# An encoder layer on 8 cores: opening tiles in whole transfers, four GLA output tiles ahead of the last key job, expert numbers in halves

## The chip, the cores and the metric

The kernel runs on all 8 cores of one Trainium2 chip as one program with different data per core. There is no traffic between the cores: each computes the output of 64 of the 512 tokens and loads all weights that it needs itself. The metric is the device time of the slowest core in microseconds (us).

## What is computed

One encoder layer, in float32. The reference, cut to its frame:

```python
h = x + hybrid_mixer(rms_norm(x, norm1_g), w_in, ..., w_out)      # 4 GLA heads ++ 16 dilated attention heads, then w_out
x = h + peer_ffn(rms_norm(h, norm2_g), w_q, sub_keys, expert_u, expert_v)
out = rms_norm(x, final_norm_g)

def peer_ffn(h, w_q, sub_keys, expert_u, expert_v):               # 8 heads, 128 x 128 experts, top 16 per head
    q = einsum('td,de->te', x, w_q).reshape(T, 8, 2, 128)
    s = einsum('thcd,hckd->thck', q, sub_keys)
    sc, si = top_k(s, 16)
    top_sc, top_ci = top_k(sc[:, :, 0, :, None] + sc[:, :, 1, None, :], 16)
    experts = i1 * 128 + i2
    a = gelu(einsum('td,thkd->thk', x, expert_u[experts]))
    return einsum('thk,thkd->td', softmax(top_sc) * a, expert_v[experts])
```

The last part fetches, for each of 64 tokens and 8 heads, 16 rows of `expert_u` and 16 of `expert_v`, 8 KB each: 134 MB per core.

## The kernel before

**Tiles.** All weights come in tiles of 1 MB (128 partitions x 2048 float32). The list `ORDER` (L56) names 85 of them in the order in which TensorE takes them; tile m below is entry m. The norm's input, transposed, comes in four more loads of the same size (`x_t`, "x 0" to "x 3"). `LOADS` (L77) is the order of the loads: x 0, w 0, w 1, x 1, w 2, x 2, w 3, x 3, then tiles 4, 5 and so on. SyncE (L400) issues them in that order and waits before each until its buffer is free (`place_free`, L379).

**Buffers.** `PLACES` (L172) gives each load a place: a ring of 7 (`ring`), so that load n takes the place of load n-7, until the late places join: 11 more in the space of `act` (here `late`) and of `w_parts` (`ring_more`), each from the end of one of the `ab` tiles on (`FREE_AFTER`, `ADDED`, L156 to L158). The place of a tile that is split (below) is free when VectorE has made its low part; that of another tile when TensorE is done with it.

**Splits.** av, gate, gk, ak, ab and xt tiles are multiplied in float32r as a high and a low part: ScalarE copies the high part (`split`, L477), VectorE subtracts for the low part (`rest`, L1147), TensorE does three products. `w_hi` and `w_lo` hold two tiles each. The features x are split in the same way, times the norm's gain in `const` (`features_hi` L562, `features_lo` L1250), and their squares are summed (`squares` L559, `add_squares` L1239). Tiles gq, gr, aq, gv, og, oa and q are multiplied as they come: 4 matmuls of 512 columns on the core's own 64 tokens (L765, L776, L787).

**Opening.** x 0 and w 0 come in four column quarters each (8 transfers of 256 KB, L405 and L406, interleaved, each row 2 KB), with a semaphore per quarter; ScalarE and VectorE work through them a quarter of x and a quarter of w in turn (L569, L1255). ScalarE's queue first loads the whole table `const` (166 KB, L565) and waits for it. TensorE runs 26 matmuls on ones, then `row_tile` of tile 0. GpSimd loads the gate tables (L430 to L433, 1.2 MB) after the low parts of w 0.

**The middle.** An attention pair a (two heads) goes through pair_a (logits), bias and maximum on VectorE, the exponential on ScalarE, pair_b (probabilities transposed), count_probs on VectorE, two additions on GpSimd, pair_c (values), `values` on VectorE. Pairs 0 to 3 have their keys from the four ak tiles (48 matmuls each), pairs 4 to 7 from the four ab tiles, which together hold the keys of the last four ("the last key job", `four_columns_tile`, L708). An output tile og or oa multiplies 128 rows of w_out by the GLA or attention output; og 0 to 3 need GLA value block 0, og 4 to 7 block 1, oa a needs pair a. In `before` (L799) and `after` (L887) it is written by hand what a tile waits for and which pair steps stand behind it. The order around the change is

```python
ORDER = (... + ["ak", "ak", "oa", "ak", "oa"] + ["ab", "oa", "ab", "ab", "ab"]
         + ["oa", "og", "og", "og", "og", "oa", "og", "oa", "og", "oa", "og", "og", "oa"] + ["q"] * 16)
```

The first "ak" here is tile 46, the first "ab" tile 51, the first "q" tile 69, and GpSimd loads the sub-keys (1 MB) after the third ab tile.

**Routing and gathers.** When four q tiles are done (heads 2b and 2b+1), `route(b)` on VectorE (L1296) finds the top 16 of each half key, of their 256 sums, and from these the 16 expert numbers per partition: `sixteen` (L1271) takes 8, removes them, takes 8 more; then the numbers are decoded (L1309 to L1319) and s_experts rises by one. GpSimd (L461) issues one indirect transfer of 1 MB per (head pair, rank): 16 u gathers, then v and u in turn, 128 in all. VectorE reduces each u gather against the features (L1547, `ring` and others), TensorE adds each v gather into the output (L1126). route(0) and route(1) come before the first dot, route(2) and route(3) between dots.

## Time and profile before

| | us |
|---|---|
| median of 3 runs | 796.73 (796.52 to 797.53) |
| the profiled execution, its own time | 794.4 |
| its span on the slowest core, core 2 | 792.5 |
| spans of the 8 cores | 784.4 to 792.5 |
| DMA, whole span | 231.84 MB, mean 293 GB/s |
| TensorE busy, VectorE busy | 578.9, 358.8 |

The sum of a prediction is made in the profiled execution, whose own time is 1.9 us above its span and 2.3 us below the median. All rows are of core 2 where nothing else is said. A queue named q1 is SyncE's, q0 is GpSimd's. Gathers are 1 MB like the weight tiles.

### The profile page before, as it was taken

The page shows a single profiled execution, that of the slowest core. Times are in us where ns is not written, and L with a number is a line of the kernel's source. Part 1 is how long each engine was busy: PE and PEld are TensorE (multiplying, and loading weights), DVE is VectorE, ACT ScalarE, POOL GpSimd, SP SyncE. Part 2 cuts the span into 40 slices and gives each one's busy share as a digit, 9 for nine tenths or more (in the row PEclk, how much of TensorE's full clock was granted, in tenths as well). Part 3 has the DMA queues.
Part 4 walks back from the last instruction along what each step waited for, and adds up shares of the span by engine and source line. Part 5 has one row for each costly group of instructions (what it writes and reads, how often), then busy time and mean ns, then how long its engine had stood idle before and what let it go on. Part 6 is the DMA issues. An engine that isn't in the chain of part 4 may idle for free.

```text
span 792.5 us, 6810 instructions; the slowest of 8 cores (784.4 to 792.5 us)
## 1 busy us (share of the span) xinstructions
PE 578.9 (73%) x2678; PEld 313.1 (40%) x2678; DVE 358.8 (45%) x577; ACT 141.9 (18%) x186; POOL 200.0 (25%) x171
## 2 busy tenths in 40 slices
PE   7799999999999999999820446554545545555665
PEld 7587666686787879445310111110101111111111
DVE  2784767353123451544799833334333343343100
ACT  3746474322033220103010100000000000000100
POOL 0110011000000000101548364444443444454200
PEclk9899999999999999999955775657575766565899
DMA  7994845988888349999999999999999999999995
GB/s 146 338 328 162 265 160 166 311 270 290 256 266 279 115 131 313 332 339 341 331 310 332 340 340 331 342 333 336 333 335 334 332 344 336 335 336 341 332 342 198
DMA packets 33298, 231.84 MB, mean 293 GB/s; under 512 B 3745, under 2 KB 3889, under 8 KB 5617
## 3 DMA queue, kind: packets, MB, share of 16 engines
q0 software_dynamic: 19152, 137.37, 51.4%
q1 hardware_dynamic: 13970, 93.86, 36.9%
q8 instruction: 21, 0.34, 0.2%
q10 hardware_dynamic: 144, 0.17, 0.1%
q14 instruction: 11, 0.09, 0.1%
HBM read 230.86 MB, written 0.52 MB: 292 GB/s over the span
## 4 chain that ended last, share of the span: by engine, by line
PE 44%; DMA 42%; DVE 5%; issue 4%; POOL 2%; ACT 2%; SPq 1%; DVEq 0%; POOLq 0%; ACTq 0%
DMA late<-peer_v,vbuf 35%; PE psum L765 7%; DMA ring_more<-peer_v,vbuf 6%; PE psum L787 3%; PE psum L703 3%; PE psum L1126 3%; PE psum L737 3%; PE psum L705 3%; PE psum L704 3%; PE psum L738 3%; PE psum L739 3%; PE psum L776 2%; DMA ring<-weights 2%; PE psum L720 1%; PE psum L721 1%
## 5 line engine op out<-in xcount | busy, mean ns | idle before, releaser
L1126 PE MATMUL psum<-late 128*64 128x512 f32 x232 | 90.5, 925 | 67.8 <-DMA late<-peer_v,vbuf 67.8
L1547 DVE SCALAR_TENSOR_TENSOR ring<-ring,late 128x2048 f32<-128x2048 f32 x37 | 84.5, 2293 | 114.8 <-DMA ring<-peer_u,vbuf 114.8
L1126 PE MATMUL psum<-ring_more,late 128*64 128x512 f32 x128 | 48.5, 902 | 77.8 <-DVE late L1555 47.1
L1126 PE MATMUL psum<-ring,late 128*64 128x512 f32 x152 | 55.1, 864 | 42.2 <-DMA ring<-peer_v,vbuf 42.2
L1147 DVE TENSOR_TENSOR w_parts<-ring,w_parts 128x2048 fp32r<-128x2048 f32 x23 | 53.0, 2305 | 55.6 <-ACT w_parts L477 55.5
L1126 PEld LDWEIGHTS psum<-late 128*64 128x64 f32 x232 | 19.6, 188 | 139.6 <-DMA late<-peer_v,vbuf 109.2
L465 POOL DMA_INDIRECT late<-peer_v,vbuf x29 | 53.6, 1847 | 71.8 <-PE psum L1126 67.9
L669 ACT ACTIVATE vbuf<-vbuf 128x16 f32<-128x16 f32 x4 | 0.9, 216 | 313.7 <-DVE ring_more L1547 313.7
L1547 DVE SCALAR_TENSOR_TENSOR ring_more<-ring_more,late 128x2048 f32<-128x2048 f32 x16 | 36.7, 2291 | 44.5 <-DMA ring_more<-peer_u,vbuf 44.5
L1126 PEld LDWEIGHTS psum<-ring_more,late 128*64 128x64 f32 x128 | 10.7, 188 | 115.9 <-DVE late L1555 53.4
L477 ACT CAST w_parts<-ring 128x2048 fp32r<-128x2048 f32 x24 | 45.6, 1900 | 35.8 <-PE psum L722 14.4
L703 PE MATMUL psum<-act,w_parts 128*128 128x512 f32 (+1 forms) x128 | 49.1, 383 | 0.0
L737 PE MATMUL psum<-w_parts,act 128*128 128x512 f32 x96 | 40.1, 417 | 10.1 <-DVE w_parts L1259 4.3
L705 PE MATMUL psum<-act,w_parts 128*128 128x512 f32 (+1 forms) x128 | 46.5, 364 | 0.0
L704 PE MATMUL psum<-act,w_parts 128*128 128x512 f32 (+1 forms) x128 | 46.4, 363 | 0.0
L1126 PEld LDWEIGHTS psum<-ring,late 128*64 128x64 f32 x152 | 12.0, 177 | 84.6 <-DMA ring<-peer_v,vbuf 67.1
L465 POOL DMA_INDIRECT ring<-peer_u,vbuf x37 | 41.4, 1120 | 14.3 <-issue 10.7
L739 PE MATMUL psum<-w_parts,act 128*128 128x512 f32 x96 | 39.0, 407 | 0.0
L738 PE MATMUL psum<-w_parts,act 128*128 128x512 f32 x96 | 39.0, 406 | 0.0
L465 POOL DMA_INDIRECT ring<-peer_v,vbuf x19 | 29.8, 1566 | 34.9 <-PE psum L1126 32.5
L465 POOL DMA_INDIRECT ring_more<-peer_v,vbuf x16 | 25.6, 1600 | 43.0 <-PE psum L1126 29.2
L765 PE MATMUL psum<-ring,own_x 128*64 128x512 f32 x160 | 36.3, 598 | 0.0
(243 smaller groups left out, 929.3 us busy)
## 6 DMA issues: line engine op xcount, KB each, us to landing
ring<-weights SPq DMA_DIRECT2D x64, 1024.0 KB, 10.4
late<-weights SPq DMA_DIRECT2D x10, 1024.0 KB, 21.2
ring_more<-weights SPq DMA_DIRECT2D x5, 1024.0 KB, 26.2
ring<-x_tok SPq DMA_DIRECT2D x4, 1024.0 KB, 11.7
ring<-x_t SPq DMA_DIRECT2D x3, 1024.0 KB, 20.2
ring<-x_t SPq DMA_DIRECT2D x4, 256.0 KB, 9.4
ring<-weights SPq DMA_DIRECT2D x4, 256.0 KB, 10.2
ring<-gate_w SPq DMA_DIRECT2D x1, 1024.0 KB, 22.7
```

The source lines that it names most:

```text
L465: pool.indirect_dma_start(buffer(n), None, peer_u if what == "u" else peer_v, bass.IndirectOffsetOnAxis(experts[:, r:r + 1], 0)).then_inc( ...
L477: nc.scalar.copy(w_hi[:, w % 2], buffer(n)).then_inc(s_w_hi, 1)
L703: nc.tensor.matmul(o, hi[:, k], act_hi[:, k, 0:tokens], start=(k == 0), stop=False)
L704: nc.tensor.matmul(o, lo[:, k], act_hi[:, k, 0:tokens], start=False, stop=False)
L705: last = nc.tensor.matmul(o, hi[:, k], act_lo[:, k, 0:tokens], start=False, stop=(k == KD - 1))
L737: nc.tensor.matmul(psum[:, s], x_hi, hi[:, i], start=(k == 0), stop=False)
L738: nc.tensor.matmul(psum[:, s], x_hi, lo[:, i], start=False, stop=False)
L739: last = nc.tensor.matmul(psum[:, s], x_lo, hi[:, i], start=False, stop=(k == KD - 1))
L765: last = nc.tensor.matmul(psum[OWN * half:OWN * (half + 1), bank], tokens(QUARTER * features + i), tile_in[:, i], start=(first and i < 2), ...
L1126: last = nc.tensor.matmul(psum[OWN * e:OWN * (e + 1), H_BANKS[i]], spread[:, b % 2, k], v_rows[:, BLOCK * c:BLOCK * (c + 1)], start=False, ...
L1147: nc.vector.tensor_tensor(w_lo[:, w % 2], buffer(turn_of(m)), w_hi[:, w % 2].bitcast(F32), ALU.subtract).then_inc(s_w_lo, 1)
L1547: nc.vector.scalar_tensor_tensor(out=row, in0=row, scalar=1.0, in1=n2, op0=ALU.mult, op1=ALU.mult, accum_out=dots[:, r:r + 1]).then_inc(s_ ...
```

## The change

1. The opening: x 0 and w 0 are two whole transfers of 1 MB with 8 KB rows, the first two of SyncE's loop. The table comes in three parts: the 16 columns of the first norm's gain alone in front (s_gain_table), the other 316 columns in two transfers which ScalarE issues after the high part of w 0. ScalarE makes the high parts of all four quarters of x 0, then those of w 0; VectorE the low parts in the same order. GpSimd's gate tables wait for the second `squares` instead of the low parts of w 0.
2. `ORDER`: og 0 to og 3 stand among the ak tiles and behind the last, oa 2 too; the four ab tiles follow one another; 9 output tiles instead of 13 stand between the last ab tile and the q tiles. The steps of pair 3 are all done before the first ab tile, which takes the banks 6, 7, 5 and 4, each after a wait of its own. pair_b(4) and pair_c(4) wait until the keys have left their bank. The first late place is now taken by tile 65 instead of tile 61.
3. `route`: the first 8 of the 256 sums are found and decoded (`expert_ids`), s_experts rises; then they are removed and the other 8 are found and decoded. A gather of rank r waits for s_experts of r // 8.

```diff
-         + ["ak", "ak", "oa", "ak", "oa"] + ["ab", "oa", "ab", "ab", "ab"]
-         + ["oa", "og", "og", "og", "og", "oa", "og", "oa", "og", "oa", "og", "og", "oa"] + ["q"] * 16)
+         + ["ak", "og", "ak", "og", "oa", "ak", "og", "oa", "oa", "og"] + ["ab"] * 4
+         + ["oa", "og", "og", "og", "og", "oa", "oa", "oa", "oa"] + ["q"] * 16)
...
-AB_BANKS = (6, 0, 1, 4)
+AB_BANKS = (6, 7, 5, 4)
...
-            for i in range(QUARTER):
-                c = slice(BLOCK * i, BLOCK * (i + 1))
-                sp.dma_start(buffer(0)[:, c], x_t[0, :, c]).then_inc(s_x_part[i], 16)
-                sp.dma_start(buffer(1)[:, c], weights[0, :, c]).then_inc(s_w_part[i], 16)
-            for n in range(2, FIRST_GATHER):
+            for n in range(FIRST_GATHER):
...
-            pool.wait_ge(s_first_lo, QUARTER)
+            pool.wait_ge(s_x_square, 2)
...
-                pool.wait_ge(s_experts, r // TOPK + 1)
+                pool.wait_ge(s_experts, r // EIGHT + 1)
...
-            eng.dma_start(const[:, :], table).then_inc(s_table, 16)
+            eng.dma_start(const[:, C_N1:C_N2], table[:, C_N1:C_N2]).then_inc(s_gain_table, 16)
             eng.wait_ge(s_ones, 1)
             nc.scalar.activation(a_r, ones[:, 0:1], ACT.Copy)
-            eng.wait_ge(s_table, 16)
+            eng.wait_ge(s_gain_table, 16)
+            landed(eng, turn_of_features(0))
             for i in range(QUARTER):
-                eng.wait_ge(s_x_part[i], 16)
                 features_hi(i)
-                eng.wait_ge(s_w_part[i], 16)
+            landed(eng, turn_of(0))
+            for i in range(QUARTER):
                 c = slice(BLOCK * i, BLOCK * (i + 1))
                 nc.scalar.copy(w_hi[:, 0, c], buffer(turn_of(0))[:, c]).then_inc(s_first_hi, 1)
+            for c in (slice(0, C_N1), slice(C_N2, NCONST)):
+                eng.dma_start(const[:, c], table[:, c]).then_inc(s_table, 16)
             squares(0)
...
-                    for j in (3, 1, 2, 0):
+                    for j in (3, 0, 1, 2):
...
-                        if k == 0 and j == 3:
-                            pe.wait_ge(s_ak_taken, ALONE)
-                        elif k == 0 and j == 0:
-                            pe.wait_ge(s_biased, ALONE)
+                        if k == 0:
+                            pe.wait_ge((s_biased, s_counted, s_y_att, s_ak_taken)[j], ALONE)
...
+            def expert_ids(b, c):
+
+                c8 = slice(EIGHT * c, EIGHT * (c + 1))
...
+                nc.vector.tensor_copy(experts[:, TOPK * b + EIGHT * c:TOPK * b + EIGHT * (c + 1)], expert_f[:, c8]).then_inc(s_experts, 1)
...
-                sixteen((pair_sum, pair_cut, top, place))
...
+                for c in range(2):
+                    values = pair_cut if c else pair_sum
+                    c8 = slice(EIGHT * c, EIGHT * (c + 1))
+                    if c:
+                        apart()
+                        link(nc.vector.match_replace(pair_cut, top[:, 0:EIGHT], pair_sum, LOW))
+                    apart()
+                    link(nc.vector.max(top[:, c8], values))
+                    apart()
+                    link(nc.vector.max_index(place[:, c8], top[:, c8], values))
+                    expert_ids(b, c)
```

**ScalarE at the start of the program**, before (L562 is a quarter of x 0 high, L574 a quarter of w 0 high, L559 the squares, L477 the high part of w 1):

```order
L565 DMA const<-table 128x332
L567 ACT_TABLE_LOAD
L567 ACTIVATE work<-ones 128x1 [waits s_ones]
L562 ACTIVATE act<-ring,const 128x512 [waits s_x_part0,s_table]
L574 CAST w_parts<-ring 128x512 [waits s_w_part0]
L562 ACTIVATE act<-ring,const 128x512 [waits s_x_part1]
L574 CAST w_parts<-ring 128x512 [waits s_w_part1]
```

and of the change:

```order
L561 DMA const<-table 128x16
L563 ACT_TABLE_LOAD
L563 ACTIVATE work<-ones 128x1 [waits s_ones]
L558 ACTIVATE act<-ring,const 128x512 [waits s_raw0,s_gain_table]
L558 ACTIVATE act<-ring,const 128x512 x3
L571 CAST w_parts<-ring 128x512 [waits s_raw1]
L571 CAST w_parts<-ring 128x512 x3
L573 DMA const<-table 128x256
L573 DMA const<-table 128x60
L555 ACTIVATE work<-ring 128x2048
L473 CAST w_parts<-ring 128x2048 [waits s_raw2]
```

The first activation waits for one whole x transfer and a small table; two issues of the table's rest stand ahead of the squares and of the high part of w 1.

**TensorE from the end of the last ak tile to the first ab tile**, before (L787 is an output tile, L1001 pair_a, L720 to L722 the ab tile):

```order
L705 MATMUL psum<-act,w_parts 128x384
L787 MATMUL psum<-ring,own_x 64x512 [waits s_raw5,s_y_gained]
L787 MATMUL psum<-ring,own_x 64x512 x3
L1001 MATMUL psum<-work 128x384 [waits s_biased,s_ak_taken]
L720 MATMUL psum<-act,w_parts 128x384 [waits s_ak_taken,s_v_rows,s_w_lo]
L721 MATMUL psum<-act,w_parts 128x384
```

and of the change (L784 is the output tile, L998 pair_a, L1007 pair_b):

```order
L704 MATMUL psum<-act,w_parts 128x384
L784 MATMUL psum<-ring,y_gla 64x512 [waits s_raw0]
L784 MATMUL psum<-ring,y_gla 64x512 x3
L998 MATMUL psum<-work 128x384 [waits s_biased,s_ak_taken]
L784 MATMUL psum<-ring,own_x 64x512 [waits s_raw1,s_y_gained]
L784 MATMUL psum<-ring,own_x 64x512 x3
L784 MATMUL psum<-ring,own_x 64x512 [waits s_raw2,s_y_gained]
L784 MATMUL psum<-ring,own_x 64x512 x3
L1007 MATMUL psum<-const,work 128x128 [waits s_counted,s_probs]
L1007 MATMUL psum<-const,work 128x128 x2
L784 MATMUL psum<-ring,y_gla 64x512 [waits s_raw3]
L784 MATMUL psum<-ring,y_gla 64x512 x3
```

Four output tiles with all steps of pair 3 stand where one stood; pair_c(3) follows them, and then the first ab tile, which holds no step of pair 3 any more. Two more og tiles stand behind the ak tiles before.

## Rows read from the trace of the kernel before

**Rows 1.** The page's 40 slices of 19.8 us: busy tenths of the 16 DMA engines.
```profile
DMA  7994845988888349999999999999999999999995
```

**Rows 2.** Windows by stage of core 2, from and to, length, engines, clock, DMA share, GB/s.
```profile
core 2: us, PE busy (x) PEld busy (x) DVE busy (x) ACT busy (x) POOL busy (x), PEclk, DMA share, GB/s
260.00:270.00 10.00, 9.50 (x61) 7.13 (x60) 4.74 (x8) 0.77 (x1) 0.91 (x2) 1.00 0.01 2
...
290.00:295.00 5.00, 5.00 (x27) 3.37 (x26) 2.13 (x5) 1.90 (x1) 0.00 (x0) 1.00 0.02 7
295.00:370.00 75.00, 73.01 (x488) 46.18 (x488) 28.93 (x81) 11.21 (x18) 3.29 (x7) 1.00 0.99 327
...
385.00:783.00 398.00, 205.71 (x566) 47.92 (x566) 173.20 (x226) 10.44 (x21) 170.62 (x118) 0.67 0.99 334
783.00:792.50 9.50, 3.59 (x18) 1.15 (x14) 1.73 (x4) 1.58 (x5) 0.00 (x0) 0.94 0.17 63
```

**Rows 3.** Timeline of the opening (start us, us, engine, line): ScalarE, VectorE, TensorE.
```profile
9.33 0.72 ACT L562 ACTIVATE act<-ring,const 128x512 fp32r<-128x512 f32 x1 [6.58 <-DMA const<-table]
...
20.49 0.62 ACT L574 CAST w_parts<-ring 128x512 fp32r<-128x512 f32 x1 [2.63 <-DMA ring<-weights]
21.02 1.91 ACT L559 ACTIVATE work<-ring 128x2048 f32<-128x2048 f32 x1
23.42 1.91 ACT L477 CAST w_parts<-ring 128x2048 fp32r<-128x2048 f32 x1 [0.50 <-DMA ring<-weights]
...
25.43 2.29 DVE L1147 TENSOR_TENSOR w_parts<-ring,w_parts 128x2048 fp32r<-128x2048 f32 x1 [0.52 <-ACT w_parts L477]
...
28.53 0.76 PE L737 MATMUL psum<-w_parts,act 128*128 128x512 f32 x1 [4.23 <-DVE act L1250]
```

**Rows 4.** Windows of the opening on core 2, and last one of core 3, its neighbour.
```profile
0.00:9.00 9.00, 7.86 (x48) 7.86 (x49) 0.17 (x1) 1.49 (x2) 0.20 (x4) 1.00 0.61 57
9.00:12.00 3.00, 0.68 (x7) 0.49 (x5) 0.86 (x2) 1.39 (x3) 0.00 (x0) 1.00 0.98 274
12.00:21.00 9.00, 8.00 (x27) 6.13 (x27) 4.13 (x6) 3.79 (x6) 0.00 (x0) 0.81 0.93 217
...
12.00:21.00 9.00, 8.85 (x32) 7.07 (x33) 4.28 (x8) 5.03 (x7) 0.96 (x2) 0.81 0.99 281
```

**Rows 5.** Window at the second weight tile, core 2.
```profile
28.50:33.50 5.00, 4.97 (x12) 3.94 (x13) 4.09 (x6) 4.47 (x4) 0.00 (x0) 0.50 1.02 351
```

**Rows 6.** Timeline of SyncE's issues from the release of ring places to the late buffers.
```profile
293.40 1.04 SPq L416 DMA_DIRECT2D ring<-weights  x2
294.50 2.11 SPq L416 DMA_DIRECT2D late<-weights  x2
```

**Rows 7.** The chain of waits, 266 to 280 us, two output tiles: start us, us, what.
```profile
266.28 1.87 PE psum L787 x8
...
279.23 1.87 PE psum L787 x8
```

**Rows 8.** DMA queues, 376 to 377 us, then 385 to 390 us: packets, MB, share.
```profile
q0 software_dynamic: 6, 0.05, 18.1%
...
q1 hardware_dynamic: 39, 0.20, 11.7%
```

**Rows 9.** Timeline of GpSimd: the first gather.
```profile
372.36 0.99 POOL L465 DMA_INDIRECT ring_more<-peer_u,vbuf  x1 [36.22 <-DVE vbuf L1319]
```

**Rows 10.** Timeline of VectorE in the first routing.
```profile
367.12 0.41 DVE L1281 MATCH_REPLACE8 own_x<-vbuf,own_x 128x256 f32<-128x256 f32 x1
...
367.85 0.41 DVE L1289 MAX8 vbuf<-own_x 128x8 f32<-128x256 f32 x1
...
368.48 0.42 DVE L1293 FIND_INDEX8 vbuf<-vbuf,own_x 128x8 uint32<-128x256 f32 x1
...
370.25 0.69 DVE L1316 TENSOR_TENSOR vbuf<-vbuf 128x512 f32<-128x512 f32 x1
...
371.90 0.17 DVE L1319 CAST vbuf<-vbuf 128x16 uint32<-128x16 f32 x1
```

More of the change, by code:

```diff
@@ L88 @@
 EARLY_DOTS = 4
+EIGHT = TOPK // 2
 ROUNDS = HEAD_BLOCKS * TOPK
@@ L130, in bank_of @@
     if m in M_AK:
-        return (3, 1, 4, 1)[M_AK.index(m)]
+        return (3, 2, 4, 4)[M_AK.index(m)]
     return 4
@@ L185, in uses @@
 def uses(n):
-    first = FIRST_GATHER if n >= FIRST_GATHER else 2
+    first = FIRST_GATHER if n >= FIRST_GATHER else 0
     return sum(place_of(i) == place_of(n) for i in range(first, n + 1))
@@ L326, in layer @@
         s_gather = [sem(f"s_gather{n}") for n in range(FIRST_ONCE)]
-        s_x_part, s_w_part = [[sem(f"{name}{i}") for i in range(QUARTER)] for name in ("s_x_part", "s_w_part")]
-        s_first_hi, s_first_lo = sem("s_first_hi"), sem("s_first_lo")
+        s_first_hi, s_first_lo, s_gain_table = sem("s_first_hi"), sem("s_first_lo"), sem("s_gain_table")
         s_w_hi, s_w_lo, s_tile_done = sem("s_w_hi"), sem("s_w_lo"), sem("s_tile_done")
@@ L803, in before @@
                 elif m == M_GQ[0]:
+                    pe.wait_ge(s_table, 32)
                     pe.wait_ge(s_own_x, 1)
@@ L829, in before @@
                 elif m == M_AK[3]:
-                    pe.wait_ge(s_ak_taken, 2)
-                elif m == M_AB[0]:
-                    pe.wait_ge(s_v_rows, 2 * AT)
+                    pe.wait_ge(s_ak_taken, 3)
                 elif m == M_OG[0]:
+                    pe.wait_ge(s_gla_y, 1)
+                elif m == M_OG[4]:
                     pe.wait_ge(s_gla_y, 2)
-                    pe.wait_ge(s_ak_taken, ALONE + 3)
                 elif m in M_OA:
                     if m == M_OA[0]:
-                        pe.wait_ge(s_v_rows, 2 * AT)
+                        pe.wait_ge(s_ak_taken, 2)
                     pe.wait_ge(s_y_gained, M_OA.index(m) + 1)
@@ L874, in between @@
                     turn_heads(1)
-                elif m == M_AB[0] and k == 1:
-                    pair_b(3)
-                elif m == M_AB[0] and k == 3:
-                    pair_c(3)
                 for a in range(ALONE - 1):
@@ L894, in after @@
                     pair_a(0)
-                elif m == M_OA[1]:
+                elif m == M_OG[2]:
                     pair_a(3)
+                elif m == M_OA[2]:
+                    pair_b(3)
+                elif m == M_OG[3]:
+                    pair_c(3)
                 elif m == M_OA[3]:
                     pair_a(4)
-                elif m == M_OG[0]:
+                elif m == M_OG[4]:
                     pair_a(5)
-                elif m == M_OG[1]:
+                elif m == M_OG[5]:
                     pair_b(4)
                     pair_a(6)
-                elif m == M_OG[2]:
+                elif m == M_OG[6]:
                     pair_c(4)
@@ L907, in after @@
                     pair_a(7)
-                elif m == M_OG[3]:
+                elif m == M_OG[7]:
                     pair_c(5)
                     pair_b(6)
-                elif m == M_OG[4]:
+                elif m == M_OA[4]:
                     pair_c(6)
                     pair_b(7)
-                elif m == M_OG[5]:
+                elif m == M_OA[5]:
                     pair_c(7)
-                elif m == M_OG[7]:
+                elif m == M_OA[6]:
                     pe.wait_ge(s_att_square, 1)
@@ L1004, in pair_b @@
                 pe.wait_ge(s_probs, a + 1)
+                if a == ALONE:
+                    pe.wait_ge(s_ak_taken, ALONE + 2)
                 if a:
@@ L1013, in pair_c @@
                 pe.wait_ge(s_counted, a + 1)
+                if a == ALONE:
+                    pe.wait_ge(s_ak_taken, ALONE + 3)
                 if a:
@@ L1252, in features_lo @@
                     scalar=const[:, C_N1 + k:C_N1 + k + 1], in1=act_hi[:, k].bitcast(F32), op0=ALU.mult, op1=ALU.subtract).then_inc(s_act_lo, 1)
-            dve.wait_ge(s_table, 16)
+            dve.wait_ge(s_gain_table, 16)
             for i in range(QUARTER):
                 features_lo(i)
+            for i in range(QUARTER):
                 dve.wait_ge(s_first_hi, i + 1)
@@ L1294, in sixteen @@
                 link.after(last)
+            def expert_ids(b, c):
+                c8 = slice(EIGHT * c, EIGHT * (c + 1))
+                link.mark(nc.vector.tensor_single_scalar(place_2[:, 0, c8], place[:, c8], 4, ALU.logical_shift_right))
+                link(nc.vector.tensor_single_scalar(place_2[:, 1, c8], place[:, c8], TOPK - 1, ALU.bitwise_and))
+                link(nc.vector.tensor_copy(place_f[:, :, c8], place_2[:, :, c8]))
+                by_place = [P, 2, EIGHT, TOPK]
+                link(nc.vector.tensor_tensor(picked[:, :, c8], place_f[:, :, c8].unsqueeze(3).broadcast_to(by_place),
+                                             count_up.unsqueeze(1).unsqueeze(1).broadcast_to(by_place), ALU.is_equal))
+                link(nc.vector.tensor_tensor(picked[:, :, c8], picked[:, :, c8], idx_f.unsqueeze(2).broadcast_to(by_place), ALU.mult))
+                link(nc.vector.tensor_reduce(sel[:, :, c8], picked[:, :, c8], AX.X, ALU.add))
+                link(nc.vector.scalar_tensor_tensor(out=expert_f[:, c8], in0=sel[:, 0, c8], scalar=float(NKEYS), in1=sel[:, 1, c8], op0=ALU.mult, op1=ALU.add))
+                nc.vector.tensor_copy(experts[:, TOPK * b + EIGHT * c:TOPK * b + EIGHT * (c + 1)], expert_f[:, c8]).then_inc(s_experts, 1)
             def route(b):
@@ L1494, in _ @@
             count_probs(3)
+            values(3)
             rest(M_AB[1])
-            values(3)
             rest(M_AB[2])
```

11 lines of the change are left out of this document (1 added, 10 removed).

## The prediction

> **What bounds the kernel now.** I read the page's slices first, then windows by stage, then the waits where one stage passes into the next. In the slices [rows 1] the DMA engines are free in part up to the 14th slice and full from the 16th to the last but one. The windows put the border near 295 us: between 260 and 270 us DMA moves 2 GB/s while TensorE is busy 9.50 of 10 us, from 295 us on its share is 0.99, at 327 to 334 GB/s, up to 783 us; 9.5 us follow [rows 2]. So there are two kernels in a row: up to some 290 us TensorE is the bound and all 7 ring places are full; behind that the end is the moment at which DMA becomes continuous plus the bytes still to come. One transfer of 1 MB (1.049 million bytes) takes 3.14 us at 334 GB/s. A change ahead of 290 us gains by as much as it moves that moment forward; one that lets DMA carry tiles while it idled gains 3.14 us a tile, if nothing idles later.
>
> Check of this view: at 293.40 us SyncE releases tile 59, and within 1.1 us tiles 60 and 61 [rows 6]; the window 290 to 295 moves 7 GB/s [rows 2], so data flow from about 295.4 us, 2 us behind the issue. 26 tiles (59 to 84) and the sub-keys are left: 27 x 3.14 = 84.8, so the weights end at 380.2. 128 gathers take 401.9: 782.1, where the trace has 783. It closes to 1 us.
>
> **Part 1, the opening.** The chain to the second weight tile runs: last quarter of w 0 at 20.49, squares, high part of w 1 at 23.42, low part at 25.43, TensorE at 28.53 [rows 3]. From there on TensorE does not pause, so S, the time by which 28.53 comes earlier, reaches all that follows. What the whole transfers give depends on the DMA rate of the first microseconds. Before, it was 57 GB/s over the first 9 us, then 274, then 217 up to 21 us, then 352 [rows 4].
> From the landing of w 0 to the second tile: 4 copies of 0.62, two issues of 0.5 (SyncE's two take 1.04 [rows 6]), squares 1.91, high part of w 1 1.91, and the 3.1 from the start of its low part to the matmul, 25.43 to 28.53 [rows 3]: 10.4 us. w 1 lands meanwhile.
> Good end: 8 KB rows flow at 334 GB/s from about 2.4 us (an estimate: start plus the 2 us lag seen above). The two transfers are through at 8.7, landed by 9.7, the second tile starts at 20.1: S = 8.4.
> Bad end: the first 9 us carry their 0.51 MB whatever the transfers look like, and 334 GB/s follow. w 0 lands at 14.8, the second tile starts at 25.2: S = 3.3.
> The half clock at the second tile adds: from 28.5 to 33.5 TensorE was granted 0.50 after a pause of 4.23 us [rows 3, 5], at a cost of half of those 5 us, 2.5. The first tile's 36 matmuls take about 7.6 us at full clock (12 took 5 us at half [rows 5]) and begin some 1.4 us behind w 0, so they end shortly before the second is ready, and the pause and a part of this cost go; VectorE, busy 4.09 of 5 us there [rows 5], allows perhaps half of it. I take the middle of the ends, 5.9, and 0.8 for the clock: **S = 6.7**, bounds 3.3 to 10. The gate tables and the rest of the const table come later now; their users stand behind all four opening tiles, so this costs nothing as long as they land within those.
>
> **Part 2, the output tiles.** Without part 1, in the clock of the trace: the four og tiles put 4 x 1.87 = 7.5 us of TensorE [rows 7] ahead of the ab tiles, and four fewer stand behind them, so the end of the output tiles stays where it was; TensorE's own time is a wash. The release of ring places is what moves. After tile 49 (the last ak) came oa and ab; now it is og 52, oa 53, oa 54, og 55. The last ak tile began at 268.15, where the first output tile of the rows ends, and ended at 279.23 [rows 7]. In the change og 47 stands ahead of the third ak tile and og 49 ahead of the fourth, so it ends 3.8 us later, at 283.0; og 52 ends at 285.0 and releases load 59 (then tiles 60 to 62 at 287.7, 289.5 and 291.9). Before, load 59 went out at 293.40. Behind it the count is the same 26 tiles and sub-keys, the next places keep coming (the first late ones at 301, when DMA still works on tile 63), so DMA becomes continuous **8.4 us earlier** and the weights end at 371.8 in place of 380.2.
> Extra waits: pair 3 now runs with one output tile between pair_b and pair_c, and pairs 6 and 7 with one instead of two. GpSimd's additions and VectorE's product stand in that gap; I give them 0 to 1.5 us, and take off 0.8 because the last GLA sum is no longer the last thing ahead of h. Net 0, bounds -0.8 to +1.5. The new bank waits of the ab tile are on values that are ready: keys and maxima of pair 3 are older, `values(3)` is the one that may cost 0.3.
>
> **Part 3, the first gather.** With the weights out at 371.8 the gathers must be there in time, or DMA idles. The first was issued at 372.36 [rows 9] and its first packets show at 376 [rows 8], a 4 us lag under a full queue. Halves bring that issue forward: no match_replace (0.5 with its gap), no second max and index (1.1), three decoding steps of 256 instead of 512 elements at 0.43 instead of 0.69 each (0.8) [rows 10], less 0.3 of small steps moved ahead: 2.1 us, so 370.3. With a lag of 3 us (between 1, the issue's own 0.99 [rows 9], and 4) data start at 373.3 where the weights end at 371.8: 1.5 us of idling. The middle gives 380.2 - 373.3 = **6.9 us**, bounds 5.0 (lag 4 and waits of 1) to 8.5. Later routes cost VectorE about 1.3 us more each; gathers are issued faster than they are moved (weights still flow in 385 to 390 [rows 8], 13 us behind the first gather's issue), so nothing is added while that queue lasts. Rank 0 to 7 alone are 25 us of DMA work; the second half is out some 4 us after the first (by the same rows), so GpSimd never waits for it.
>
> **Sum.** 6.7 + 6.9 = 13.6. The profiled execution: 794.4 - 13.6 = 780.8. The median stands 2.3 above it: 796.7 - 13.6 = **783.1**.
>
> **Rivals.**
> A. *The opening gains little* (S = 2). For it: core 2 moved 2 KB rows at 274 GB/s between 9 and 12 us, and core 3 281 up to 21 us where core 2 had 217 with the same rows [rows 4]. So the rows' length is not all of it; if the bytes of any moment stay as they were, w 0 is complete at 15.5 and landed at 16.5, and the 10.4 us above give 26.9, S about 2. Against it: the rate came up to 352 when the quarters were done. Time: 796.7 - 2 - 6.9 = 787.8. The Trainium skill, DMA: Bandwidth & Descriptors, in its Specifications, sets 512 B as the shortest transfer at line rate; by that rule quarter rows of 2 KB lose nothing, and the opening would go as in this rival. The 274 GB/s agrees with it, the 57 GB/s of the first 9 us neither way.
> B. *The earlier weights are wasted.* TensorE's chain to h grows by 3 us through the single-tile gaps, and the lag is 4: data start at 377.3, the middle gives 3. Time: 796.7 - 6.7 - 3 = 787.0. Against it: in the present order three pairs already stand one tile apart, and TensorE idles 2.0 of 75 us in the whole stretch [rows 2].
> C. *Slower.* The slow start follows the bytes: the first two transfers stay at 78 GB/s (0.51 MB between 2.4 and 9 us [rows 4]) until both are complete. w 0 lands at 30.3, and the 10.4 us behind it put the second tile at 40.7, 12.2 us late. Time: 796.7 + 12.2 - 6.9 = 802.0. It decides from w 0 landing later than about 25 us. Against it: in the present run the rate rose from 57 to 274 GB/s at 9 us with 0.5 MB moved [rows 4].
> D. *The change does not do what it says*, as buffers of og tiles are released but SyncE is held by an earlier place: loads 57 and 58 wait for oa 50 and the low part of the last ak tile, both older. It would leave S alone: 790.0.
>
> **How the numbers follow.** Chances: forecast (779 to 786) 0.60, A 0.18, B 0.12, D 0.04, C 0.03, others 0.03. The range joins the forecast's bounds (best 796.7 - 10 - 8.5 = 778.2, worst 796.7 - 3.3 - 5.0 = 788.4) with A and B inside: 778.0 to 788.5. A measurement of this kernel can tell a difference of about 0.2%, 1.6 us, from none. Faster by more than that: all but C and part of the others, 0.95; within it 0.02; slower 0.03.
>
> **What would show it.** Right: the second weight tile's first matmul at 20 to 25 us; DMA's share 0.9 or more from about 280 us (287 less the opening); the first gather issued near 363 and the last byte near 769; a DMA gap of 0 to 3 us ahead of the gathers. Wrong: the second tile at 27 or later (A), a gap over 4 us or an output-tile end over 2 us late relative to the last ab tile (B), a low DMA share in 440 to 460 us, where VectorE's route(3) lets the queue drain.

## The result

The changed kernel takes **785.33 us** (median of 4 executions, 784.94 to 786.38), beside 796.88 us of the kernel before on the same chip: ratio 0.9853, 95% interval 0.984 to 0.9866, so 11.5 us less. The prediction was 783.1 us with a range of 778.0 to 788.5. The profiled execution took 785.45 us with a span of 783.6 on its slowest core, core 2. In the later comparisons part of the executions had one or more pairs of cores at a lower granted clock; numbers of these are taken from the other pairs, called undisturbed.

### The profile after

The page's slices of 19.6 us, busy tenths of the DMA engines, answer to [rows 1]:

```profile
DMA  8994666989887779999999999999999999999995
```

DMA is full from the 16th slice on in both, but the 14th and 15th, 3 and 4 tenths before, have 7 and 7 now.

Windows of the opening on core 2 (length, engines with instruction counts, granted TensorE clock, DMA share, GB/s), for [rows 4, 5]:

```profile
0.00:9.00 9.00, 7.60 (x52) 7.41 (x52) 0.17 (x1) 1.49 (x2) 0.20 (x4) 1.00 0.69 176
9.00:12.00 3.00, 0.00 (x0) 0.00 (x0) 1.80 (x3) 2.56 (x4) 0.00 (x0) 0.86 1.00 328
12.00:21.00 9.00, 6.91 (x22) 5.58 (x23) 7.75 (x10) 7.10 (x9) 0.00 (x0) 0.67 1.01 321
14.00:17.50 3.50, 3.41 (x8) 2.76 (x9) 2.62 (x4) 3.50 (x4) 0.00 (x0) 0.50 0.98 316
```

And its timeline, for [rows 3]:

```profile
9.37 2.56 ACT L558 ACTIVATE act<-ring,const 128x512 fp32r<-128x512 f32 x4 [6.63 <-DMA const<-table]
...
12.60 0.62 ACT L571 CAST w_parts<-ring 128x512 fp32r<-128x512 f32 x1 [0.67 <-DMA ring<-weights]
...
14.09 0.77 PE L734 MATMUL psum<-w_parts,act 128*128 128x512 f32 x1 [5.36 <-DVE w_parts L1261]
...
14.69 1.91 ACT L555 ACTIVATE work<-ring 128x2048 f32<-128x2048 f32 x1
...
16.50 1.89 ACT L473 CAST w_parts<-ring 128x2048 fp32r<-128x2048 f32 x1
...
18.62 2.29 DVE L1148 TENSOR_TENSOR w_parts<-ring,w_parts 128x2048 fp32r<-128x2048 f32 x1
```

The rate of the first 9 us is 176 GB/s instead of 57, and w 0 is there at 12.60 where its last quarter came at 20.49. The low part of w 1 starts at 18.62 instead of 25.43: 6.8 us.
```profile
12.73 0.47 PE L737 MATMUL psum<-w_parts,act 128*128 128x512 f32 x1 [3.04 <-DVE w_parts L1259]
...
12.00:17.00 5.00, 4.27 (x12) 3.40 (x13) 3.37 (x5) 2.56 (x4) 0.00 (x0) 0.66 0.91 194
```

A tile of the opening is 36 matmuls, so the 37th and the 73rd are the first of the second and of the third tile. Before, they start at 28.53 [rows 3] and

```profile
39.21 0.39 PE L737 MATMUL psum<-w_parts,act 128*128 128x512 f32 x1
```

and after the change at

```profile
24.21 0.39 PE L734 MATMUL psum<-w_parts,act 128*128 128x512 f32 x1
...
32.37 0.39 PE L734 MATMUL psum<-w_parts,act 128*128 128x512 f32 x1
```

The second tile begins 4.3 us earlier and the third 6.8 (4.2 and 6.5 in the mean of the eight cores); the 2.5 between them are the second tile's, which lost them to the half clock before.

Then the middle. Windows by stage on core 2, for [rows 2]:

```profile
260.00:270.00 10.00, 10.00 (x54) 6.86 (x55) 3.15 (x8) 0.79 (x2) 0.00 (x0) 1.00 0.51 149
270.00:280.00 10.00, 8.52 (x55) 5.82 (x55) 4.76 (x9) 1.74 (x1) 0.91 (x2) 1.00 0.58 165
280.00:285.00 5.00, 5.00 (x25) 1.73 (x27) 1.72 (x3) 2.41 (x2) 0.32 (x1) 1.00 0.71 249
285.00:290.00 5.00, 5.00 (x43) 4.37 (x38) 3.47 (x6) 0.00 (x0) 0.60 (x2) 1.00 1.02 274
290.00:365.00 75.00, 72.93 (x493) 49.91 (x493) 30.55 (x83) 13.13 (x19) 3.29 (x7) 1.00 1.00 331
...
365.00:370.00 5.00, 5.00 (x26) 1.68 (x23) 3.40 (x13) 1.83 (x2) 3.92 (x4) 1.00 0.96 293
...
385.00:774.00 389.00, 201.04 (x550) 46.86 (x552) 176.41 (x248) 9.85 (x20) 168.47 (x115) 0.66 0.99 332
774.00:783.60 9.60, 3.47 (x18) 1.05 (x14) 1.73 (x4) 1.58 (x5) 0.00 (x0) 0.95 0.16 58
```

and SyncE's issues with GpSimd's first gather, for [rows 6, 9]:

```profile
279.15 11.46 SPq L412 DMA_DIRECT2D ring<-weights  x6
...
365.17 0.99 POOL L461 DMA_INDIRECT late<-peer_u,vbuf  x1 [27.73 <-DVE vbuf L1310]
```

The load that went out at 293.40 goes out at 279.15, 14.2 us earlier; with the opening's 6.8 taken off, 7.4 are the order's. The first gather comes 7.2 us earlier (372.36 to 365.17). The tail behind the last byte is as long as before, 9.6 us against 9.5. On core 2 next to nothing is idle at the handoff to the gathers (share 0.96), but on core 0 of the same execution there is a hole:

```profile
366.00:368.00 2.00, 2.00 (x12) 0.75 (x10) 1.64 (x8) 0.00 (x0) 0.99 (x1) 1.00 0.61 258
368.00:370.00 2.00, 2.00 (x12) 0.67 (x10) 1.79 (x8) 0.28 (x1) 1.67 (x2) 1.00 0.37 57
```

Summed over 1 us windows from 350 to 410 us, DMA idles 0.0 to 0.5 us on the eight cores before, and 0.1 to 2.6 us after, 1.7 in the mean.

TensorE lost some of what it had won. On core 2 the turn of h (L1042) begins 4.9 us earlier than before (345.08 against 350.01), not 6.8. The new wait stands ahead of pair 2's last products; VectorE and TensorE there:

```profile
269.83 1.91 ACT L473 CAST w_parts<-ring 128x2048 fp32r<-128x2048 f32 x1 [0.91 <-DMA ring<-weights]
...
271.78 2.29 DVE L1148 TENSOR_TENSOR w_parts<-ring,w_parts 128x2048 fp32r<-128x2048 f32 x1 [3.51 <-ACT w_parts L473]
...
273.99 0.55 DVE L1404 TENSOR_TENSOR work<-psum,work 128x384 f32<-128x384 f32 x1
...
274.59 0.57 PE L1026 MATMUL psum<-work,vbuf 128*64 128x64 f32 x12 [0.98 <-DVE work L1404]
```

The waits of core 2 between 250 and 340 us (engine, tile and line, releaser: us in total, times, longest):

```profile
PE psum L1030 <- POOL work L455: 1.5, 3, 0.5
...
PE psum L1026 <- DVE work L1404: 1.0, 1, 1.0
```

and before, where L1029 and L459 are the lines of the first:

```profile
PE psum L1029 <- POOL work L459: 1.0, 2, 0.5
```

Of the first there was one more than before, 0.5 us; the second is new. Together 1.5 of the 1.9 us. The load of ab 0 is late, so its low part (`rest(M_AB[0])`, L1148) starts only at 271.78, and `count_probs(2)` (L1404), whose input is ready, stands behind it in VectorE's order.

### The profile page after: what moved, and what is told of

Same layout as the page of the kernel before. It is cut to its first block, busy times and chain, and to the rows that moved or that the text cites. A ratio compares the mean times of both kernels' runs of the same rounds, so it can differ in the third digit from the quotient of the medians.

```text
span 783.6 us, 6844 instructions; the slowest of 8 cores (776.4 to 783.6 us)
## 1 busy us (share of the span) xinstructions
PE 574.6 (73%) x2678; PEld 310.8 (40%) x2678; DVE 363.4 (46%) x609; ACT 141.5 (18%) x186; POOL 202.6 (26%) x171
## 4 chain that ended last, share of the span: by engine, by line
PE 43%; DMA 41%; DVE 6%; issue 4%; POOL 3%; ACT 2%; another core or an unknown queue 1%; DVEq 0%; POOLq 0%; SPq 0%; ACTq 0%
DMA late<-peer_v,vbuf 29%; PE psum L762 6%; DMA ring<-peer_v,vbuf 6%; DMA ring<-peer_u,vbuf 4%; PE psum L734 3%; PE psum L735 3%; PE psum L736 3%; PE psum L784 3%; PE psum L702 3%; PE psum L704 3%; PE psum L703 3%; PE psum L1127 2%; DMA ring<-weights 2%; PE psum L773 2%; PE psum L717 1%
## 5 line engine op out<-in xcount | busy, mean ns | idle before, releaser
L1127 PE MATMUL psum<-late 128*64 128x512 f32 x232 | 87.8, 901 | 98.9 <-DMA late<-peer_v,vbuf 53.0
L1127 PEld LDWEIGHTS psum<-late 128*64 128x64 f32 x232 | 19.6, 188 | 169.4 <-DMA late<-peer_v,vbuf 86.6
L1127 PE MATMUL psum<-ring,late 128*64 128x512 f32 x152 | 56.7, 886 | 40.7 <-DMA ring<-peer_v,vbuf 40.7
L1148 DVE TENSOR_TENSOR w_parts<-ring,w_parts 128x2048 fp32r<-128x2048 f32 x23 | 52.7, 2292 | 58.2 <-ACT w_parts L473 58.0
L461 POOL DMA_INDIRECT late<-peer_v,vbuf x29 | 49.6, 1711 | 56.6 <-PE psum L1127 49.2
L461 POOL DMA_INDIRECT ring<-peer_u,vbuf x37 | 44.4, 1200 | 24.0 <-issue 10.1
L734 PE MATMUL psum<-w_parts,act 128*128 128x512 f32 x96 | 39.0, 407 | 7.0 <-DVE w_parts L1261 5.4
L461 POOL DMA_INDIRECT ring_more<-peer_v,vbuf x16 | 27.9, 1742 | 43.3 <-PE psum L1127 31.4
L735 PE MATMUL psum<-w_parts,act 128*128 128x512 f32 x96 | 38.2, 397 | 0.0
L736 PE MATMUL psum<-w_parts,act 128*128 128x512 f32 x96 | 38.1, 397 | 0.0
```

The source lines that it names most:

```text
L461: pool.indirect_dma_start(buffer(n), None, peer_u if what == "u" else peer_v, bass.IndirectOffsetOnAxis(experts[:, r:r + 1], 0)).then_inc( ...
L734: nc.tensor.matmul(psum[:, s], x_hi, hi[:, i], start=(k == 0), stop=False)
L735: nc.tensor.matmul(psum[:, s], x_hi, lo[:, i], start=False, stop=False)
L736: last = nc.tensor.matmul(psum[:, s], x_lo, hi[:, i], start=False, stop=(k == KD - 1))
L1127: last = nc.tensor.matmul(psum[OWN * e:OWN * (e + 1), H_BANKS[i]], spread[:, b % 2, k], v_rows[:, BLOCK * c:BLOCK * (c + 1)], start=False, ...
L1148: nc.vector.tensor_tensor(w_lo[:, w % 2], buffer(turn_of(m)), w_hi[:, w % 2].bitcast(F32), ALU.subtract).then_inc(s_w_lo, 1)
```

## The experiments

Each was run in turns with the kernel before, those of one call on one chip. The last column is the span of the later core of a pair (0-1, 2-3, 4-5, 6-7), in the mean over the undisturbed pairs; the number after +- is its standard error. A kernel's time is the largest of four such spans plus some 2 us.

| call | kernel | median of the undisturbed executions, us (their number, if under three) | ratio to before, 95% | pair span, us |
|---|---|---|---|---|
| 1 | before | 792.5 | | 788.8 +- 0.2 |
| 1 | e1_no_halves | 785.99 | 0.9918 (0.9904 to 0.9933) | 782.8 +- 0.2 |
| 1 | e2_old_opening | 787.04 | 0.9932 (0.9917 to 0.9947) | 783.3 +- 0.3 |
| 1 | e3_old_order | 788.74 | 0.9956 (0.9943 to 0.997) | 785.1 +- 0.3 |
| 1 | e4_full_table | 784.28 | 0.9904 (0.9888 to 0.9921) | 781.3 +- 0.3 |
| 2 | before | 789.5 | | 786.8 +- 0.2 |
| 2 | e5_change_again | none undisturbed | | 776.1 +- 0.5 |
| 2 | e6_opening_only | 784.27 (one) | | 781.0 +- 0.3 |
| 2 | e7_rest_warm | 775.78 | 0.9826 (0.981 to 0.9841) | 773.0 +- 0.2 |
| 2 | e8_quarters_gain | 785.98 | 0.9956 (0.9941 to 0.9972) | 782.5 +- 0.3 |
| 3 | before | 789.0 | | 786.7 +- 0.2 |
| 3 | e9_change | 778.9 (two) | 0.9872 (0.9844 to 0.9901) | 776.1 +- 0.4 |
| 3 | e10_old_opening_again | 785.2 | 0.9956 (0.9933 to 0.9978) | 781.7 +- 0.4 |
| 3 | e11_no_halves_again | none undisturbed | | 777.6 +- 0.3 |
| 3 | e12_rest_later | 777.61 (one) | | 774.9 +- 0.3 |

The theory: opening 6.7 us, order and halves together 6.9, of which the halves are worth what they shorten the hole ahead of the gathers. The rivals: the opening gives little; the halves are hidden by the queue.

### One part undone: e1, e2, e3

```
# e1_no_halves: route() and the gathers' wait as before
-   pool.wait_ge(s_experts, r // EIGHT + 1)
+   pool.wait_ge(s_experts, r // TOPK + 1)
# e2_old_opening: SyncE, ScalarE, VectorE and GpSimd's wait as before
+   sp.dma_start(buffer(0)[:, c], x_t[0, :, c]).then_inc(s_x_part[i], 16)
+   sp.dma_start(buffer(1)[:, c], weights[0, :, c]).then_inc(s_w_part[i], 16)
...
-   eng.dma_start(const[:, C_N1:C_N2], table[:, C_N1:C_N2]).then_inc(s_gain_table, 16)
+   eng.dma_start(const[:, :], table).then_inc(s_table, 16)
# e3_old_order: ORDER, the places of the pairs, the banks and values(3) as before
```

> The changed kernel with the expert numbers again formed in one piece of sixteen. The first gather is then issued about 2.3 us later than in the changed kernel (367.4 instead of 365.2 on core 2), and its first rows come about 3 us behind the issue, at 370.4. Theory (the hole before the gathers bounds the end): the weights end at 367 to 369, so a hole of 2 to 3 us opens in the DMA share just there and the time is 787.3 us (+2.0). Rival (the transfers that are already queued cover the handoff): no hole grows and the time stays at 785.3.

> The changed kernel with the opening of before: quarters of the first two transfers and the whole table in front. Theory (everything up to the loads near 280 us is bound by TensorE, and all of it follows the opening): the second tile starts 6.8 us later and so does the end: 792.1 us (+6.8). Rival (what is won in the opening is partly lost again at a later wait for a table or at the start of the gathers): +3 to +5, 788.3 to 790.3.

> The kernel before with the new opening and the halves, without the four output tiles ahead and without the new places of the products. Theory (the order sets from where the DMA engines run without a break; the halves are worth nothing where the weights end late): the load that was issued at 293.4 comes at 286.6, the weights end near 373.4 and the first gather is issued near 363.3, so it waits in its queue and brings nothing: 790.0 us (+4.7 over the changed kernel, all of which is the order and the halves together). Rival (the halves count by themselves whatever the order): 787.7. Second rival (the order is worth all of the 7.4 us by which the load came earlier beyond the opening): 792.7.

Measured: 786.0, 787.0 and 788.7 us. None can be held against 785.3, since the kernel before had 792.5 in this call; e4 (784.3) is the nearest reference. Against it, by medians: halves 1.7, opening 2.8, order 4.5; by pair spans 1.5, 2.0 and 3.8. So e3's theory (4.7) fits within 1 us and e1's (2.0) within 0.5; the opening's 6.8 is missed by far, and so are the 3 to 5 of e2's rival, by less. In its trace e3 has no hole, with the halves in it; core 2:

```profile
366.00:368.00 2.00, 2.00 (x12) 0.75 (x10) 1.75 (x7) 0.09 (x1) 0.45 (x1) 1.00 0.96 324
368.00:370.00 2.00, 2.00 (x12) 0.70 (x10) 1.72 (x8) 0.00 (x0) 1.50 (x2) 1.00 1.07 373
```

Over its eight cores the idle time there is 0.0 to 0.7 us: with the old order the halves have nothing to shorten.

The shortfall of the opening has a partner in the clock. In this call TensorE was granted 0.81 in whole stretches between 22 and 60 us and again near 140, which the traces of before and after do not have; e4, core 2:

```profile
24.00:32.00 8.00, 8.00 (x33) 6.62 (x32) 7.40 (x9) 6.01 (x6) 1.25 (x3) 0.81 1.01 326
138.00:142.00 4.00, 4.00 (x27) 1.89 (x23) 0.00 (x0) 0.00 (x0) 0.00 (x0) 0.81 0.94 244
```

Each window's length times what its clock lacks of 1, summed from 8 to 370 us and averaged over the undisturbed cores, is the clock lost: before 4.8 us, after 3.5, e2 8.3, e4 10.4. The kernel with the new opening lost some 2 us more than the one with the old. The loss begins at the front: in the mean of eight cores the third tile starts at 33.1 us in e4 and at 37.3 in e2, 4.2 apart where the first comparison had 6.5. Whether the opening is worth 2.8 or 6.8 had to be run again, with its reference beside it (e9, e10).

### The whole table in front: e4

```
-   eng.dma_start(const[:, C_N1:C_N2], table[:, C_N1:C_N2]).then_inc(s_gain_table, 16)
+   eng.dma_start(const[:, :], table).then_inc(s_gain_table, 16)
...
-   for c in (slice(0, C_N1), slice(C_N2, NCONST)):
-       eng.dma_start(const[:, c], table[:, c]).then_inc(s_table, 16)
```

> The changed kernel with the whole table (166 KB) instead of the gain's 8 KB in front of the first high part; the first transfers are still whole. Theory (it was the quarters with their 2 KB rows that cost, not the table's bytes; both traces show the first high part of core 2 at 9.3 to 9.4 us whatever the table's size): 0 to +0.6 us, 785.3 to 785.9. Rival (the table in three parts of rows shares the queues with the first tiles and comes later): the first high part moves by 2 us or more, 787.3 or more.

Measured: 784.3. The low part of w 1 starts between 17.3 and 18.6 us on its cores, as after the change (17.0 to 18.6). The first high part starts at 8.8 us in the mean of its cores, after the change at 8.4, so the rival's 2 us did not show. The 20 times smaller table in front brings next to nothing; the call holds no run of the changed kernel that would tell 0.6 us.

### The changed kernel and one part alone: e5, e6

> The changed kernel itself once more, as the measure for the others of this call and of the last, where the kernel before took 792.5 us instead of 796.9 and the granted clock of TensorE dipped to 0.81 in several stretches. Theory (the parts add up): without the old opening, the old order and the undivided numbers that cost 787.0, 788.7 and 786.0 there, it takes 784.3 to 784.8. Rival (the change gains 11.5 us on any day): 781.0.

> The kernel before with the new opening alone. Theory (the halves bring nothing while the weights end behind the first gather, and the opening brings what the kernel with opening and halves but the old order brought, 3.8 us): 788.7. Rival (the opening moves all that follows by its 6.8 us): 785.7. Second rival (part of those 3.8 us was the halves'): 790.8.

e6 is the kernel before with the new opening of the change and nothing else. Pair spans: before 786.8, e6 781.0, e5 776.1. So the opening alone gives 5.8 us and the order with the halves 4.9 +- 0.6 more, 10.7 in all. The theory of e5 (8 us below the kernel before) fell with its reference; 10.7 is nearer to its rival's 11.5. e6's expected 788.7 came from the call with the poor clock and fell; its rival 785.7 was nearer.

### What the quarters cost: e8

```
-   landed(eng, turn_of_features(0))
    for i in range(QUARTER):
+       eng.wait_ge(s_x_part[i], 16)
        features_hi(i)
+       eng.wait_ge(s_w_part[i], 16)
```

with the transfers of SyncE in quarters, the gain's part of the table still alone in front.

> The changed kernel with the quarters of the first two transfers again, but with the gain's part of the table alone in front. Theory (the quarters' 2 KB rows are what made the first 9 us slow, 57 GB/s instead of 176): as with the old opening, 2.0 to 3.0 us slower than the changed kernel. Rival (the whole table in front was half of it): within 1 us of the changed kernel.

Measured: pair span 782.5, 6.4 us above e5, so the mechanism is the one named and its size, taken from call 1, was too small; the rival falls. Its opening on core 2:

```profile
0.00:9.00 9.00, 7.73 (x52) 7.54 (x52) 0.17 (x1) 1.49 (x2) 0.20 (x4) 1.00 0.60 52
9.00:12.00 3.00, 0.00 (x0) 0.03 (x1) 1.50 (x3) 1.88 (x3) 0.00 (x0) 0.91 1.00 322
12.00:21.00 9.00, 7.74 (x27) 5.96 (x27) 4.10 (x6) 3.72 (x6) 0.00 (x0) 0.84 0.90 228
```

and one of SyncE's issues:

```profile
2.67 3.45 SPq L407 DMA_DIRECT2D ring<-x_t  x1
```

With quarters the first 9 us carry 52 GB/s at a DMA share of 0.60; whole transfers carry 176 at 0.69. The engines are nearly as busy, with a third of the bytes. The first high part still starts at 9.67. So the size of the table is not the cost: the whole gain of the opening is the quarters'. e8 changes the rows' length, the number of transfers and the turns of ScalarE and VectorE together, but its trace tells which of them holds the bytes back. SyncE's issue of 3.45 us begins when four quarters (1 MB) are already out, and by 9 us not half of that has been moved, so it is the queue that holds SyncE up. SyncE's queue on core 2 (packets, MB, share of 16 engines), from 5 to 9 and from 9 to 12 us, in e8:

```profile
q1 hardware_dynamic: 162, 0.30, 84.3%
...
q1 hardware_dynamic: 536, 0.97, 100.4%
```

and after the change:

```profile
q1 hardware_dynamic: 123, 0.88, 88.6%
...
q1 hardware_dynamic: 134, 0.98, 99.7%
```

The share times 16 engines times the window, divided by the packets, is what one packet took. Up to 9 us a packet of a quarter's row took 0.33 us and one of a whole row, four times as long, 0.46; from 9 us on they took 0.09 and 0.36. So between 5 and 9 us a short packet cost nearly three quarters of a long one, and from 9 us on a quarter of it: at the start of the kernel it is the short rows that hold the bytes back. The Trainium skill (DMA: Bandwidth & Descriptors, Specifications) has 512 B as the shortest transfer at line rate; from 9 us on this trace agrees (322 GB/s with 2 KB rows), but the rule does not carry over to the microseconds before, and there the measurement decides.

### Opening and halves again, with their reference: e9, e10, e11

e9 is the changed kernel, e10 and e11 are the kernels of e2 and e1.

> The changed kernel as the measure for the three others of this call. With the kernel before at 789.5, undisturbed cores of it took at most 778.4, so 780: 9.5 us faster than before. Theory (the parts are worth 5.2 for the opening and 4.3 for the order with the halves): 9.5. Rival (the 11.5 us of the first comparison): 11.5.

> The changed kernel with the opening of before, next to the changed kernel itself. Theory (the quarters delay the second tile by 6.8 us and TensorE's chain carries that to the loads near 280 us): 5.2 to 6.8 us slower than the changed kernel, as the kernel with quarters and the gain alone in front was 6.0 slower. Rival (the 787.0 of the first call against 784.3 with whole transfers: much of the opening is given back): 2.7 us slower.

> The changed kernel with the expert numbers in one piece, next to the changed kernel itself. Theory (the hole in the DMA share ahead of the gathers grows by what the first gather is later): 1.5 to 2.3 us slower than the changed kernel. Rival (the queued transfers cover it): within 0.5 us.

Pair spans: e9 776.1, e10 781.7 (+5.7), e11 777.6 (+1.6). e9 is 10.1 us below the kernel before by the medians (it has two) and 10.6 by pair spans, between its theory and its rival. The opening's theory holds with 5.7, its rival of 2.7 falls: what call 1 showed belonged to that call. In clock lost, e10 has 5.5 us and e5 and e9 4.7 in the mean, 0.8 less for the new opening where call 1 had some 2 more. The shortfall, both in pair spans, is 5.7 - 2.0 = 3.7 us, of which these 2.8 are the larger part. That makes the clock its likely cause, though not shown to be the only one: no run here changed the clock of those stretches by itself. The halves bring 1.6, the lower end of the 1.5 to 2.3 expected. The hole ahead of the gathers, 350 to 410 us as above: e9 and e5 2.7 to 4.4 us (ten cores, mean 3.5), e11 3.4 to 5.3 (four cores, mean 4.4).

The hole is 3.5 us here and was 1.7 in the first comparison. The likely reason is that the transfers ran faster here: from 305 to 355 us, in the middle of the weights, a core moved 342 GB/s in e9 and 336 after the change in the first comparison, which makes some 1.5 us over the 28 MB of weights and sub-keys (an estimate), and 108 MB of gathers (from the 120th to the 228th MB of a core) took 318.9 to 320.0 us against 322.3 to 323.5 (summed from 2 us windows). Faster transfers end the weights earlier, and the first gather, which hangs on TensorE and VectorE, does not follow.

A hole is not lost in full, though. Core 5 of e9 with its neighbour, core 4, over the same stretch; core 4:

```profile
359.00:362.00 3.00, 1.85 (x16) 1.18 (x14) 0.00 (x0) 0.96 (x2) 0.00 (x0) 1.00 0.98 322
362.00:365.00 3.00, 3.00 (x36) 1.89 (x34) 2.35 (x13) 0.00 (x0) 0.00 (x0) 1.00 1.00 421
365.00:368.00 3.00, 3.00 (x54) 2.72 (x52) 2.68 (x14) 2.36 (x4) 0.00 (x0) 1.00 1.03 431
368.00:371.00 3.00, 3.00 (x18) 1.05 (x16) 2.57 (x10) 0.39 (x1) 0.99 (x1) 1.00 0.22 93
```

and core 5:

```profile
362.00:365.00 3.00, 3.00 (x16) 1.05 (x14) 2.55 (x9) 0.12 (x1) 1.14 (x2) 1.00 0.00 0
...
368.00:371.00 3.00, 3.00 (x19) 1.59 (x19) 0.55 (x2) 1.34 (x4) 2.26 (x3) 1.00 1.00 407
```

While core 5 moves nothing, core 4 moves 421 GB/s instead of 322; two slices later it is nearly the other way round. The Trainium skill (HBM Reference, Specifications (TRN2)) says that the two cores of a domain share its bandwidth and that a core alone measures well above its share, about 425 GB/s; this trace agrees, with 421 GB/s while the neighbour moved nothing.

### Two waits taken away: e7 and e12

```
# both
-   rest(M_AB[0])
    count_probs(2)
+   rest(M_AB[0])
# e7_rest_warm alone
-WARM_UP = 26
+WARM_UP = 44
```

> The changed kernel with two edits: the low part of the first key job's weights moves on VectorE behind the product of pair 2, and 44 instead of 26 pairs of warm-up products run ahead of the first tile. Theory (TensorE's chain up to the loads near 280 sets the end): the 0.98 us wait before pair 2's last product goes, and the products of the first tile at half clock (14.1 to 17.6 us on core 2 in the changed kernel) run at full clock, 1.6 us: 2.0 to 2.6 us faster than the changed kernel. Rival (a granted clock that was not lowered there is lowered later instead): the warm-up brings nothing and the kernel is within 1 us of the changed one.

> The changed kernel with the low part of the first key job's weights moved behind the product of pair 2 on VectorE, and nothing else. In the trace of the version with this edit and the longer warm-up the waits of 0.94 and 0.50 us before pair 2's last product are gone. Theory (those 1.4 us are on the chain to the end, the warm-up brings the other 2.4 to 3 us of that version's 4): 1.4 us faster than the changed kernel. Rival (the loads that the products free are bound elsewhere): within 0.4 us.

Measured: e12 774.9, 1.2 +- 0.5 us below e9, and e7 773.0, 3.0 +- 0.5 below e5. In e7's trace the products of pair 2 follow without a wait on VectorE (core 2):

```profile
272.43 0.57 PE L1026 MATMUL psum<-work,vbuf 128*64 128x64 f32 x12
```

and TensorE goes from its warm-up (to 13.5 us) into the first tile at full clock:

```profile
9.00:14.00 5.00, 5.00 (x44) 4.92 (x43) 4.31 (x7) 4.27 (x7) 0.00 (x0) 1.00 1.03 323
14.00:20.00 6.00, 6.00 (x28) 4.91 (x28) 5.37 (x5) 5.03 (x7) 0.00 (x0) 1.00 0.99 310
```

where the changed kernel had 0.72 and 0.67 in the same windows. All eight cores of e7 have 1.00 there, and its clock lost from 8 to 370 us is 1.1 us. Its third tile starts at 29.9 us in the mean of the cores, 1.7 before that of the changed kernel in the first comparison (31.6). So the wait is worth 1.2 of the 1.4 us expected, and the warm-up, by difference, the other 1.8. e7 is the fastest version, 775.8 us beside 789.5 before. Both theories hold in their direction; e7's 3.0 is a little above its 2.0 to 2.6, and the rival, a clock that is taken later instead, did not show.

## Why the prediction came out as it did

**The opening (S = 6.7).** The sum was right, but two of its terms missed in opposite directions, and that they cancelled is luck. The 5.9 were for the start of the second tile, which came 4.3 us earlier (28.53 to 24.21). The 0.8 were for the clock, and the second tile, at full clock, gave back 2.5. Together they are the 6.8 by which the third tile came earlier on core 2, 6.5 in the mean of the eight cores; undone or done alone, the part is worth 5.7 to 5.8 us in pair spans.

The prediction's chain from w 0 to the second tile was not the one that bound. w 0 landed between the two ends, as the rate of the first 9 us is neither 57 nor 334 GB/s but 176, and the low part of w 1 starts at 18.62; but TensorE is at the first tile until 24.21, without a pause from 14.09 on. That tile now starts 1.4 us later than before and has a quarter of its matmuls at half clock. The sentence that the pause would shrink holds for the second tile, whose pause of 4.23 us is gone; the one ahead of the first tile grew from 3.04 to 5.36. The prediction did not look at the half clock that the first tile had before. In clock lost the opening brought 1.3 us in the first comparison (4.8 to 3.5).

**The order.** Load 59 came 14.2 us earlier, 7.4 beyond the opening where 8.4 were worked out. The term that was mis-sized is "TensorE's own time is a wash", "Net 0": it allowed up to 1.5 us of waits and took 0, and the trace has 1.5 of new waits in 1.9 us lost. Two thirds of these 1.5 stand before pair 2's products, which the prediction did not look at, since they had not moved. What moved was a load: ab 0 landed late and its low part stood ahead. TensorE lost 1.9 us up to h, and so the first gather came 7.2 us earlier (6.8 - 1.9 + 2.3) and not 8.8 (6.7 + 2.1).

**The halves.** From the start of route(0) to the first gather it is 7.36 us instead of 9.62, 2.3 against 2.1 predicted. On the clock they gave 1.6.

**The hole.** 1.5 us were expected, 1.7 is the mean of the first comparison's trace, and 3.5 that of the later ones. So the middle is 4.9 +- 0.6 us in the later calls, just under its bounds of 5.0 to 8.5, and about 4.7 in the first comparison if the opening is put at its 6.8.

**The sum** was 13.6; measured 11.5 (10.1 to 10.7 in the later calls). The bytes tell where the 2 us are missing: the 120th MB, in the middle of the first gathers, comes 11.2 us earlier in the mean of the eight cores, so they were lost ahead of it, and 1.9 are the delay of h. Behind it the two traces lose another 1.8 us (108 MB of gathers take 321.3 us before, 323.1 after, in the mean), which the medians do not show: the profiled execution of before lay 2.3 us under its median. In e6, with the order and the numbers as before, and in e5 the same bytes take 319.1 us each in the mean, so this is not the order's or the halves'. Of the signs named beforehand, the second tile (24.2, expected 20 to 25) and the gap ahead of the gathers (0.1 to 2.6 us) came as said; DMA's share reached 0.9 at 285 instead of 280 us on core 2, the first gather was issued at 365.2 instead of 363, and the last byte came at 774 instead of 769.

**The rivals.** A (the opening gives 2) fell: the second tile came 4.3 us earlier and the third 6.8. Its reason, that 2 KB rows are not what is slow, fell with e8 for the first 9 us and held behind them. B named waits on TensorE's chain, at 3 us for 1.9, and two thirds of the new ones stand outside the gaps that it named; its lag of 4 us did not show. C and D did not occur.

What stays open: why TensorE's clock dipped to 0.81 in the kernels of call 1, and whether that is the whole reason for the opening's 2.0 to 2.8 there; and 0.4 of the 1.9 us.

## What to carry to other kernels

Transfers issued in the first microseconds should be few and with long rows: cutting them so that the first quarter may arrive early cost 6 us here and brought the first product forward by 1.4 (12.7 instead of 14.1 on core 2), behind which TensorE then waited for the last quarter. Where a ring makes loads wait for compute, moving work to the front changes when every later load lands, so check which low or high part a late load puts ahead of something ready in an in-order engine, and keep TensorE busy over its opening pause. The gain from releasing loads earlier ends at the next producer, here the expert numbers; fetch both forward together, and count a hole on one core against its neighbour that shares the bandwidth.
